# A deep weight ring loaded from two DMA queues, with eight units in rooms of later buffers

## The chip, the cores and the metric

The kernel runs on the eight cores of one Trainium2 chip. Every core runs the same program on its own 64 of the 512 tokens and reads all weights itself; nothing is exchanged between cores. The metric is the device time in microseconds of the slowest core. In the names below TensorE is PE, VectorE is DVE, ScalarE is ACT, GpSimd is POOL and SyncE is SP.

## The reference

Two layers of a streaming encoder in float32, 512 tokens of width 1024. Layer 0 is half-step SwiGLU, mLSTM mixer, half-step SwiGLU; layer 1 is half-step SwiGLU, sliding-window attention, half-step SwiGLU. Each sub-layer has an RMSNorm before and behind it:

```python
def swiglu(h, w_gate, w_up, w_down):            # 1024 -> 2816 -> 1024
    return (jax.nn.silu(h @ w_gate) * (h @ w_up)) @ w_down
for i in range(DEPTH):
    f1 = swiglu(rmsnorm(x, g[0]), ffn_w_gate[i, 0], ffn_w_up[i, 0], ffn_w_down[i, 0])
    x = x + 0.5 * rmsnorm(f1, g[1])
    hm = rmsnorm(x, g[2])
    y = mlstm_mixer(hm, ...) if i % 3 == 0 else swa_mixer(hm, ...)
    x = x + rmsnorm(y, g[3])
    f2 = swiglu(rmsnorm(x, g[4]), ffn_w_gate[i, 1], ffn_w_up[i, 1], ffn_w_down[i, 1])
    x = x + 0.5 * rmsnorm(f2, g[5])
```

## The kernel before

Weights stream from HBM in units of 512 KB (`UNIT = 1024` columns on 128 partitions). A unit of the first FFN and of the mixer lands in `raw`, a ring of four. ACT rounds it to a high part (`split_hi`, L759), DVE subtracts to get the low part (`split_lo`, L1320), and PE multiplies high by high, high by low and low by high (`three`, L2008). The parts stand in a ring of four, later six (`w_hi`, `w_lo`, `tail_hi`, `tail_lo`).

The stages in order are: first FFN (all 512 tokens), mLSTM mixer (33 units from `B_M`), FFN 0 (66 units from `B_F[0]`), FFN 1 (66 units), attention (18 units from `B_W`) and FFN 2 (66 units from `B_F[2]`). The last four units of the mixer (from `B_DEEP = B_F[0] - RING`) and everything behind them use the deep ring: 26 rooms (`FIRST_LAP`, `DEEP = 26`) that are made of buffers whose first use is over. The first lap fills each room once its buffer is free. From the second lap on unit `u` takes the room of unit `u - 26`, and SP issues its load when the low part of that unit has been made (`lo_split`). From the output projection of the attention on (`WHOLE`, the last 74 units) weights are not split: PE reads them as they are (L2014), four instructions to a unit, and a room is free when PE has used it (`unit_used`).

All loads are issued by SP, in the order of the program, each behind the wait for its room; an issue whose wait has not come true holds all issues behind it. The mixer's value projection has its second half (`M_V1`, four units) between the keys (`M_K`) and the output gate (`M_O`); `M_OUT` is the mixer's output projection.

Between stages stands a boundary. PE ends the stage, ACT squares the sums and takes a root, DVE adds to the residual `xt`, PE turns it, ACT rounds the turned blocks (`xs_hi`, L1121, k = 0 to 7), DVE makes `xs_lo` (L1874), and PE starts the next stage. ACT and DVE make splits in between, after k = 3. In the attention the probabilities of the two key heads are made one after the other (`turn_probs`, `window_values`), among the units of the output projection, and `spread_own_gain(3)` spreads a gain over partitions.

Of the kernel before, what the change touches and what calls it, by code (L numbers as in the profile page):

```python
# [29 lines left out]
P = 128  # L30
# [17 lines left out]
HEADS = 8  # L48
# [109 lines left out]

def splits_to(u):

    return min(u + 1, WHOLE[0])
# [85 lines left out]
DEEP = len(FIRST_LAP)  # L247

# [5 lines left out]
def build(nc, x_t, consts_d, pads_d, window_d, gains_d, gate_up, down, stream, out_d):  # L254
    with ExitStack() as ctx:
# [38 lines left out]
        with ExitStack() as own:  # L294
            xs_hi = sb("xs_hi", [P, KT, TQ], F32R, own)
            xs_lo = sb("xs_lo", [P, KT, TQ], F32R, own)
            with ExitStack() as mix:
                m_v = sb("m_v", [P, TT, HEADS, DV1], F32, mix)
                m_o = sb("m_o", [P, HEADS, DV], F32, mix)
# [9 lines left out]
            with ExitStack() as mix:  # L309
# [4 lines left out]
                with ExitStack() as use:  # L314
                    use.enter_context(nc.sbuf_tensor("h_tok_room", [P, 2, WIDE], F32))
                    hs_own = sb("hs_own", [P, 2, WIDE // P, CHUNK], F32, use)
# [4 lines left out]
                mix.enter_context(nc.sbuf_tensor("use_room", [P, 3, D], F32))  # L321
                at_own = sb("at_own", [P, KT, CHUNK], F32, mix)
# [103 lines left out]
        deep_landed += [sem(f"deep_landed{r}") for r in range(len(deep_landed), DEEP)]  # L426
        out_sent = sem("out_sent")
# [122 lines left out]
        def slot_of(u):  # L550

            if u < B_DEEP:
                return raw[:, u % RING, :], raw_landed[u % RING], 16 * (u // RING)
            r = (u - B_DEEP) % DEEP
            room, n = FIRST_LAP[r]
            home = (deep_x, deep_x_hi, deep_x_lo, spare, deep_mix, deep_mix, raw, deep_mix, deep_gain)[room]
            return home[:, n, :], deep_landed[r], landed_before[r] + 16 * ((u - B_DEEP) // DEEP + 1)

# [49 lines left out]
        def _(sp):  # L608
# [9 lines left out]
            def load_unit(u, src):  # L618
# [4 lines left out]
                if u < B_DEEP:  # L623
                    sp.wait_ge(lo_split, u - RING + 1)
                elif u >= B_DEEP + DEEP:
                    if u - DEEP in WHOLE:
                        sp.wait_ge(unit_used, u - DEEP + 1)
                    else:
                        sp.wait_ge(lo_split, splits_to(u - DEEP))
                else:  # L630
                    room, n = FIRST_LAP[u - B_DEEP]
# [28 lines left out]
            def load_lap(first, last):  # L660

                for v in range(B_DEEP + first, B_DEEP + last):
                    load_unit(v, stream[v - B_M])

            for u in range(B_M, B_DEEP):
# [6 lines left out]
                if u == B_M + M_K:  # L672
                    load_lap(0, 4)
                if u == B_M + M_V1:
                    load_lap(4, 8)
# [6 lines left out]
                load_unit(u, stream[u - B_M])  # L682
            load_lap(18, DEEP)
            for u in range(B_DEEP + DEEP, B_END):
# [41 lines left out]
        def _(act):  # L726
# [7 lines left out]
            def split_hi(u):  # L734
# [24 lines left out]
                act.activation(hi[:, at, cols], src[:, cols], ACT.Copy).then_inc(hi_split, 1)  # L759

# [223 lines left out]
            def out_gate(half):  # L984

                act.wait_ge(unit_used, B_M + M_O + 4 * (half + 1))
                act.wait_ge(half_rs_ready, 1)
                act.activation(m_o[:, 4 * half:4 * half + 4, :],
# [23 lines left out]
            def mlstm():  # L1012
# [32 lines left out]
                for u in range(M_Q, M_OUT - 3):  # L1045
# [5 lines left out]
                    if u == M_V1:  # L1051

                        act.activation(xs_hi[:, :, :], x_hi[:, :, LAST].bitcast(F32), ACT.Copy).then_inc(o_input_hi, 1)
# [43 lines left out]
            def keep_gain(p):  # L1097

                for h in range(2 if p < OWN_P else 1):
                    act.wait_ge(gain_spread, p + OWN_P + 1 if p >= OWN_P else 2 * p + h + 1)  # L1100
                    act.activation((tb, tc)[h][:, :], ps[:, GAIN_BANK[h], :], ACT.Copy)
# [88 lines left out]
            def tok_round(f, c):  # L1190
                e, w = NC * f + c, CHUNKS[c]
                act.wait_ge(tok_turned, e + 1)
                if f == OWN_FFN:
                    act.activation(hs_own[:, c % 2, 0:w // P, :], turned_h(c)[:, :, OWN], ACT.Copy).then_inc(tok_lo, 1)
                    return
                act.activation(hs_hi[:, c % 2, 0:w // P, :], turned_h(c)[:, :, :], ACT.Copy).then_inc(tok_hi, 1)
# [102 lines left out]
        def _(dve):  # L1299
# [457 lines left out]
            def mlstm():  # L1757
# [15 lines left out]
                for u in range(M_Q, M_OUT - 3):  # L1773
# [14 lines left out]
                    if u == M_V1:  # L1788

                        dve.tensor_copy(xs_lo[:, :, :], x_lo[:, :, LAST].bitcast(F32)).then_inc(o_input_lo, 1)  # L1790
# [127 lines left out]
            def tok_rest(f, c):  # L1918
                e, w = NC * f + c, CHUNKS[c]
                dve.wait_ge(tok_hi, e + 1)  # L1920
                blocks = slice(0, w // P)
                dve.tensor_tensor(hs_lo[:, c % 2, blocks, :], turned_h(c)[:, :, :],
# [79 lines left out]
        def _(pe):  # L2002
# [238 lines left out]
            def spread_own_gain(p):  # L2241

                n = len(POST) * KT
                for j in range(WIDE // P):
                    for h, own in enumerate(WHERE):
                        row = KT * p + WIDE // P * h + j
                        ins = pe.matmul(ps[own, GAIN_BANK[0], j * P:(j + 1) * P],
# [248 lines left out]
            def tok_ffn(f):  # L2496
# [16 lines left out]
                if f == OWN_FFN:  # L2513
                    spread_own_gain(BEFORE[f] + 1)
# [217 lines left out]
```

## Time and profile before

| what | value |
|---|---|
| time, median of 3 runs | 815.76 us (814.31 to 816.53) |
| profiled execution | 815.39 us, span of its slowest core 813.6 us |
| spans of the eight cores | 809.0 to 813.6 us, granted clock 0.995 to 0.998 |
| PE busy | 780.4 us (96%) |
| DVE, ACT busy | 585.7 us (72%), 455.8 us (56%) |
| DMA | 168.47 MB, mean 207 GB/s, nearly all on one queue (SP's, q1) |

The span is the time between the first and the last instruction of the slowest core. The share of the DMA is the mean busy share of the core's 16 DMA engines.

### The profile page before, as it was taken

The numbers are of one execution on the slowest core, as the hardware profiler recorded it, in microseconds if no ns is written. First come the engines' busy times: TensorE is split into PE (matmuls) and PEld (weight loads), VectorE is DVE, ScalarE is ACT, GpSimd is POOL, SyncE is SP. The second block draws the span as 40 slices with busy tenths as digits, with TensorE's granted clock in tenths as the row PEclk, the third lists the DMA queues.
The fourth block names the chain that finished last, engine by engine and source line by source line (L and its number), as shares of the span: only waits on it lengthen the run. The fifth ranks groups of instructions, "written<-read, shape, count | busy, mean of one in ns | idle before, by whom it ended". The sixth has DMA issues, their size and how long they took to land.

```text
span 813.6 us, 11572 instructions; the slowest of 8 cores (809.0 to 813.6 us)
## 1 busy us (share of the span) xinstructions
PE 780.4 (96%) x4353; PEld 635.4 (78%) x4353; DVE 585.7 (72%) x886; ACT 455.8 (56%) x693; POOL 3.8 (0%) x21
## 2 busy tenths in 40 slices
PE   5999899999999999999999989999999999989995
PEld 4878899999998888898788767888888888744321
DVE  4699999999998222239779778999889998822211
ACT  5554555555565222235754758988789887834212
POOL 0000000000000000000000000000000000000000
PEclk9999999999999999999999999999999999999999
DMA  8612333333342433312774889999999999999996
GB/s 210 182 53 78 88 111 103 111 104 108 106 124 79 141 94 94 116 55 88 245 215 131 261 277 307 309 344 320 340 325 337 329 327 341 319 334 313 337 326 202
DMA packets 50138, 168.47 MB, mean 207 GB/s; under 512 B 5362, under 2 KB 8730, under 8 KB 50082
## 3 DMA queue, kind: packets, MB, share of 16 engines
q1 hardware_dynamic: 50002, 167.60, 64.5%
q8 instruction: 35, 0.57, 0.3%
q14 instruction: 21, 0.17, 0.1%
q10 hardware_dynamic: 80, 0.13, 0.0%
HBM read 167.44 MB, written 0.26 MB: 206 GB/s over the span
## 4 chain that ended last, share of the span: by engine, by line
PE 77%; DVE 9%; DMA 8%; ACT 3%; issue 2%; SPq 0%; DVEq 0%; ACTq 0%
PE ps L2008 68%; PE ps L2014 5%; DMA deep_mix<-stream 2%; DMA deep_x_lo<-stream 2%; DMA raw<-stream 2%; ACT w_hi L759 1%; DVE w_lo L1320 1%; DVE w_lo L1498 1%; PE ps L2474 1%; PE ps L2237 1%; DVE xn L1437 1%; DMA consts<-consts_in 1%; DVE oc_lo L1466 1%; DVE ta L1424 0%; DVE m_e L1696 0%
## 5 line engine op out<-in xcount | busy, mean ns | idle before, releaser
L1320 DVE TENSOR_TENSOR w_lo<-raw,w_hi 128x1024 fp32r<-128x1024 f32 (+1 forms) x73 | 86.3, 1194 | 63.8 <-ACT w_hi L759 63.6
L2008 PE MATMUL ps<-oc_hi,w_hi 128*128 128x256 f32 x448 | 127.1, 284 | 2.6 <-DVE sums L1511 2.3
L2008 PE MATMUL ps<-oc_hi,w_lo 128*128 128x256 f32 x448 | 126.8, 283 | 0.0
L2008 PE MATMUL ps<-oc_lo,w_hi 128*128 128x256 f32 x448 | 126.8, 283 | 0.0
L759 ACT ACTIVATE w_hi<-raw 128x1024 fp32r<-128x1024 f32 (+1 forms) x73 | 74.4, 1031 | 65.8 <-PE ps L2008 55.5
L2008 PEld LDWEIGHTS ps<-oc_hi,w_hi 128*128 128x128 f32 x448 | 86.0, 192 | 3.6 <-DVE w_lo L1498 3.4
L2008 PEld LDWEIGHTS ps<-oc_lo,w_hi 128*128 128x128 f32 x448 | 86.0, 192 | 0.0
L2008 PEld LDWEIGHTS ps<-oc_hi,w_lo 128*128 128x128 f32 x448 | 86.0, 192 | 0.0
L2008 PE MATMUL ps<-w_hi,xs_hi 128*128 128x512 f32 (+1 forms) x180 | 72.3, 401 | 3.8 <-DVE xs_lo L1874 2.1
L2008 PE MATMUL ps<-h_hi,w_hi 128*128 128x512 f32 (+1 forms) x198 | 72.6, 367 | 0.0
L2008 PE MATMUL ps<-h_hi,w_lo 128*128 128x512 f32 (+1 forms) x198 | 72.4, 366 | 0.0
L2008 PE MATMUL ps<-h_lo,w_hi 128*128 128x512 f32 (+1 forms) x198 | 72.4, 366 | 0.0
L2008 PE MATMUL ps<-w_hi,xs_lo 128*128 128x512 f32 (+1 forms) x180 | 69.4, 386 | 0.0
L2008 PE MATMUL ps<-w_lo,xs_hi 128*128 128x512 f32 (+1 forms) x180 | 69.4, 385 | 0.0
L2008 PE MATMUL ps<-x_hi,w_hi 128*128 128x512 f32 x128 | 51.7, 404 | 10.1 <-DVE x_lo L1345 9.1
L846 ACT ACTIVATE w_hi<-t_raw 128x512 fp32r<-128x512 f32 x64 | 38.7, 630 | 30.1 <-PE ps L2008 22.6
L2008 PE MATMUL ps<-x_lo,w_hi 128*128 128x512 f32 x128 | 50.8, 397 | 0.0
L2008 PE MATMUL ps<-x_hi,w_lo 128*128 128x512 f32 x128 | 50.8, 397 | 0.0
L2008 PEld LDWEIGHTS ps<-w_hi,xs_hi 128*128 128x128 f32 x180 | 33.8, 188 | 13.0 <-DVE w_lo L1320 2.5
L1498 DVE TENSOR_TENSOR w_lo<-t_raw,w_hi 128x512 fp32r<-128x512 f32 x64 | 43.5, 683 | 0.0
L2008 PEld LDWEIGHTS ps<-h_hi,w_hi 128*128 128x128 f32 x198 | 37.3, 189 | 6.2 <-DVE h_lo L1557 0.2
L2008 PEld LDWEIGHTS ps<-h_lo,w_hi 128*128 128x128 f32 x198 | 37.3, 189 | 6.1
(355 smaller groups left out, 1659.5 us busy)
## 6 DMA issues: line engine op xcount, KB each, us to landing
raw<-stream SPq DMA_DIRECT2D x61, 512.0 KB, 8.8
deep_mix<-stream SPq DMA_DIRECT2D x50, 512.0 KB, 14.4
raw<-gate_up SPq DMA_DIRECT2D x41, 512.0 KB, 5.1
deep_x<-stream SPq DMA_DIRECT2D x36, 512.0 KB, 15.3
deep_x_hi<-stream SPq DMA_DIRECT2D x33, 512.0 KB, 16.7
deep_x_lo<-stream SPq DMA_DIRECT2D x33, 512.0 KB, 17.2
deep_gain<-stream SPq DMA_DIRECT2D x18, 512.0 KB, 15.0
spare<-stream SPq DMA_DIRECT2D x18, 512.0 KB, 15.7
```

Of the source, the lines that this page charges most:

```text
L759: act.activation(hi[:, at, cols], src[:, cols], ACT.Copy).then_inc(hi_split, 1)
L846: ins = act.activation(w_hi[:, at, cols], product_source(q, j), ACT.Copy)
L1320: dve.tensor_tensor(lo[:, at, cols], src[:, cols], hi[:, at, cols].bitcast(F32), ALU.subtract).then_inc(lo_split, 1)
L1437: dve.scalar_tensor_tensor(out=xn[:, n, k, :], in0=x[:, tile, :], scalar=consts[:, g:g + 1], in1=rs[:, :], op0=ALU.mult, op1=ALU.mult).the ...
L1466: dve.tensor_tensor(oc_lo[:, 1:5, k, :], s_raw[k % 2], oc_hi[:, 1:5, k, :].bitcast(F32), ALU.subtract).then_inc(op_lo, 1)
L1498: ins = dve.tensor_tensor(w_lo[:, at, cols], product_source(q, j), w_hi[:, at, cols].bitcast(F32), ALU.subtract)
L2008: ins = pe.matmul(dst, lhs, rhs, start=start and n == 0, stop=stop and n == 2)
L2014: ins = pe.matmul(ps[rows, bank, :], own, weight, start=start, stop=stop)
L2237: ins = pe.matmul(ps[:, GAIN_BANK[h], j * P:(j + 1) * P], ident[0:n, row:row + 1].to_broadcast([n, P]), gain_rows[:, :], start=True, stop= ...
L2474: ins = pe.transpose(ps[:, 6 + c % 2, b * P:(b + 1) * P], h_tok[:, c % 2, b * P:(b + 1) * P], ident[:, :])
```

## The change

Three things are changed.

**Rooms.** Eight units get a room of their own in buffers that are first written later. The four value units (`AHEAD`) go to `ahead_xs` (two), `ahead_o` and `sq`; SP issues them at the keys, and the gate's units then need not wait for them in `raw`. Four units of the first lap (`LATE`, offsets 12, 13, 28 and 29 from `B_DEEP`) go to `late_hs` and `late_at`, and SP issues them behind the rest of the first lap. The deep ring so reaches 30 units ahead in its first lap, and 26 again from the third on.

**Second queue.** From the second lap on every other unit (70 in all, up to those that take the room of the last split units) is issued by ACT, on its own DMA queue, behind the high split of the unit two places after the one whose room it takes, and behind a wait for that one's low split.

**Order in the attention.** The spread of the gain moves ahead of the first turn of the probabilities, and the second turn and its values come after four units of the output projection, not around the third.

```diff
+def second_queue(u):
+    return (u - B_LAP) % 2 == 1 and slot_before(u) <= WHOLE[0] - 3
...
+LATE = {12: (0, 0), 13: (0, 1), DEEP + 2: (1, 0), DEEP + 3: (1, 1)}
+LAP_AT = [n for n in range(DEEP + len(LATE)) if n not in LATE]
+B_LAP = B_DEEP + DEEP + len(LATE)
+AHEAD = [B_M + M_V1 + n for n in range(4)]
+def slot_before(u):
+    n = u - B_LAP
+    return B_DEEP + LAP_AT[n] if n < DEEP else u - DEEP
...
                 slot, landed, _ = slot_of(u)
-                if u < B_DEEP:
-                    sp.wait_ge(lo_split, u - RING + 1)
-                elif u >= B_DEEP + DEEP:
-                    if u - DEEP in WHOLE:
-                        sp.wait_ge(unit_used, u - DEEP + 1)
+                if u in AHEAD:
+                    sp.wait_ge(unit_used, B_M)
+                    if u == AHEAD[3]:
+                        sp.wait_ge(rcol_ready, 4)
+                elif u < B_DEEP:
+                    sp.wait_ge(lo_split, u - RING + 1 - (RING if u - RING in AHEAD else 0))
+                elif u >= B_LAP:
+                    if slot_before(u) in WHOLE:
+                        sp.wait_ge(unit_used, slot_before(u) + 1)
                     else:
-                        sp.wait_ge(lo_split, splits_to(u - DEEP))
+                        sp.wait_ge(lo_split, splits_to(slot_before(u)))
+                elif u - B_DEEP in LATE:
+                    sp.wait_ge(num_done, HEADS)
...
             load_lap(18, DEEP)
-            for u in range(B_DEEP + DEEP, B_END):
+            for n in LATE:
+                load_unit(B_DEEP + n, stream[B_DEEP + n - B_M])
+            for u in range(B_LAP, B_END):
+                if second_queue(u):
+                    continue
                 load_unit(u, stream[u - B_M])
...
                 act.activation(hi[:, at, cols], src[:, cols], ACT.Copy).then_inc(hi_split, 1)
+                load_behind(u - 2)
+            def load_behind(v):
+                for u in range(B_LAP, B_END):
+                    if second_queue(u) and slot_before(u) == v:
+                        slot, landed, _ = slot_of(u)
+                        act.wait_ge(lo_split, v + 1)
+                        act.dma_start(slot, stream[u - B_M]).then_inc(landed, 16)
...
+                spread_own_gain(3, 1)
                 turn_probs(0)
                 turn_queries(1)
...
                     own_out(ub + W_OUT + k, at_own[:, k, :], k == 0, k == KT - 1)
-                    if k == 1:
+                    if k == 3:
                         turn_probs(1)
-                    if k == 2:
                         window_values(1)
-                    if k == 3:
-                        spread_own_gain(3)
```

On SP's queue the end of the first lap stood as follows; the `raw` row holds the mixer's last unit in `raw` and the first lap's four units there, and `deep_gain` is the first load of the second lap.

```order
57 L650 DMA raw<-stream 128x1024 x5
58 L650 DMA deep_mix<-stream 128x1024 x4
59 L650 DMA deep_gain<-stream 128x1024 x2
60 L650 DMA deep_mix<-stream 128x1024 x2
61 L650 DMA deep_x<-stream 128x1024 x4
62 L650 DMA spare<-stream 128x1024 x2
```

The same place on SP's queue with the change:

```order
60 L692 DMA raw<-stream 128x1024 x5
61 L692 DMA deep_mix<-stream 128x1024 x4
62 L692 DMA late_hs<-stream 128x1024 x2
63 L692 DMA late_at<-stream 128x1024 x2
64 L692 DMA deep_gain<-stream 128x1024
65 L692 DMA deep_mix<-stream 128x1024
66 L692 DMA deep_x<-stream 128x1024 x2
67 L692 DMA spare<-stream 128x1024
```

Four loads stand in between, and of the second lap SP has every other one.

On ACT the boundary between FFN 0 and FFN 1 had these rows; the two rows of `xs_hi` are k = 0 to 3 and k = 4 to 7.

```order
358 L1113 ACTIVATE t_root<-y_ss,y_part 128x1
359 L759 ACTIVATE tail_hi<-deep_mix 128x1024
360 L1121 ACTIVATE xs_hi<-ps,consts 128x128 x4
361 L759 ACTIVATE tail_hi<-deep_mix 128x1024
362 L1121 ACTIVATE xs_hi<-ps,consts 128x128 x4
```

The same boundary on ACT with the change:

```order
393 L1175 ACTIVATE t_root<-y_ss,y_part 128x1
394 L810 ACTIVATE tail_hi<-raw 128x1024
395 L1183 ACTIVATE xs_hi<-ps,consts 128x128 x4
396 L810 ACTIVATE tail_hi<-raw 128x1024
397 L819 DMA deep_x_lo<-stream 128x1024
398 L1183 ACTIVATE xs_hi<-ps,consts 128x128 x4
```

A load, with its wait for a low split of DVE, now stands ahead of the second four blocks; it is the same at the boundary between FFN 1 and the attention.

On PE the end of the attention had these rows; L2556 turns probabilities, L2563 makes values, L2247 spreads the gain and L2014 is the output projection.

```order
3610 L2014 MATMUL ps<-deep_x_hi,at_own 64x512 x2
3611 L2014 MATMUL ps<-deep_x_lo,at_own 64x512 x2
3612 L2556 MATMUL ps<-ident,b_p 128x128 x4
3613 L2014 MATMUL ps<-raw,at_own 64x512 x2
3614 L2563 MATMUL ps<-b_pt,kv_tok 64x256 x2
3615 L2014 MATMUL ps<-raw,at_own 64x512 x2
3616 L2247 MATMUL ps<-gain_rows,ident 64x128 x8
3617 L2014 MATMUL ps<-raw,at_own 64x512 x4
```

The same place on PE with the change:

```order
3606 L2315 MATMUL ps<-gain_rows,ident 64x128 x8
3607 L2624 MATMUL ps<-ident,b_p 128x128 x4
...
3613 L2081 MATMUL ps<-deep_x_hi,at_own 64x512 x2
3614 L2081 MATMUL ps<-deep_x_lo,at_own 64x512 x2
3615 L2624 MATMUL ps<-ident,b_p 128x128 x4
3616 L2631 MATMUL ps<-b_pt,kv_tok 64x256 x2
3617 L2081 MATMUL ps<-deep_x_hi,at_own 64x512 x2
3618 L2081 MATMUL ps<-deep_x_lo,at_own 64x512 x2
```

Units three and four of the projection stand ahead of the second turn, and nothing stands between the turn and its values.

## Rows read from the trace of the kernel before

**Rows 1.** Busy time by stretch of the slowest core: times, engines, clock, DMA share, GB/s.

```profile
486.00:520.00 34.00, 32.28 (x160) 25.95 (x161) 29.05 (x43) 29.38 (x46) 1.63 (x6) 1.00 0.95 307
520.00:700.00 180.00, 179.73 (x854) 148.97 (x852) 163.91 (x173) 149.14 (x178) 0.00 (x0) 1.00 1.00 331
720.00:745.00 25.00, 22.17 (x120) 10.31 (x120) 4.51 (x11) 10.25 (x31) 0.00 (x0) 0.93 0.96 320
787.00:807.00 20.00, 15.23 (x74) 4.16 (x74) 2.52 (x4) 3.84 (x7) 0.00 (x0) 1.00 0.87 286
```

**Rows 2.** The chain that ended last: start us, us, what.

```profile
412.52 27.24 PE ps L2008 x120
...
535.27 16.36 PE ps L2008 x72
...
787.87 18.88 DMA deep_x_lo<-stream
```

**Rows 3.** PE's timeline in FFN 2: start, us, instruction, idle before and releaser.

```profile
776.64 1.03 PE L2014 MATMUL ps<-deep_x_hi,hs_own 128*64 128x512 f32 x4
777.50 1.03 PE L2014 MATMUL ps<-deep_x_lo,hs_own 128*64 128x512 f32 x4
...
786.02 1.08 PE L2014 MATMUL ps<-deep_mix,hs_own 128*64 128x512 f32 x4
787.54 1.08 PE L2014 MATMUL ps<-deep_mix,hs_own 128*64 128x512 f32 x4 [0.43 <-DMA deep_mix<-stream]
```

**Rows 4.** Who waited for whom, 380 to 515 us: total, times, longest.

```profile
ACT w_hi L759 <- DMA raw<-stream: 9.9, 5, 2.9
```

**Rows 5.** SP's timeline at the end of the first lap.

```profile
483.21 2.94 SPq L650 DMA_DIRECT2D deep_mix<-stream  x4
486.62 2.24 SPq L650 DMA_DIRECT2D deep_gain<-stream  x2
```

**Rows 6.** Loads of deep_x_lo, 575 to 600 us: issue ns min/median/max, issue to landing.

```profile
L650 SPq DMA_DIRECT2D deep_x_lo<-stream x4: 656/880/1048, 581.4 to 591.1; - x4
...
DMA to landing us min/median/max: 18.2/18.5/19.4
```

**Rows 7.** Loads of raw, 720 to 735 us: issue ns, issue to landing.

```profile
L650 SPq DMA_DIRECT2D raw<-stream x4: 327/328/328, 727.9 to 732.3; - x4
...
DMA to landing us min/median/max: 5.8/6.7/7.1
```

**Rows 8.** ACT's timeline at the boundary between FFN 0 and FFN 1.

```profile
599.60 1.08 ACT L759 ACTIVATE tail_hi<-deep_mix 128x1024 fp32r<-128x1024 f32 x1
601.36 0.63 ACT L1121 ACTIVATE xs_hi<-ps,consts 128x128 fp32r<-128x128 f32 x2 [0.68 <-PE ps L2421]
```

**Rows 9.** DVE's timeline at the same boundary.

```profile
600.82 1.22 DVE L1320 TENSOR_TENSOR w_lo<-raw,w_hi 128x1024 fp32r<-128x1024 f32 x1
601.95 0.60 DVE L1874 SCALAR_TENSOR_TENSOR xs_lo<-ps,consts,xs_hi 128x128 fp32r<-128x128 f32 x2
```

**Rows 10.** PE's timeline at the end of the attention.

```profile
717.55 0.66 PE L2556 MATMUL ps<-ident,b_p 128*128 128x128 f32 x4 [1.09 <-DVE b_p L1963]
...
718.89 0.65 PE L2563 MATMUL ps<-b_pt,kv_tok 128*64 128x256 f32 x4 [0.25 <-ACT b_pt L1238]
...
724.82 1.11 PE L2556 MATMUL ps<-ident,b_p 128*128 128x128 f32 x4 [2.32 <-DVE b_p L1963]
...
729.33 1.09 PE L2247 MATMUL ps<-gain_rows,ident 40*64 40x128 f32 x16
730.35 1.94 PE L2014 MATMUL ps<-raw,at_own 128*64 128x512 f32 x8
```

**Rows 11.** ACT's timeline at the end of the attention.

```profile
719.59 0.39 ACT L1243 ACTIVATE at_own<-ps 128x256 f32<-128x256 f32 x1 [0.75 <-PE ps L2563]
...
725.97 0.60 ACT L1238 ACTIVATE b_pt<-ps 128x512 f32<-128x512 f32 x1 [2.78 <-PE ps L2556]
```

**Rows 12.** ACT's one DMA issue, the store of the result: ns.

```profile
L1145 ACTq DMA_DIRECT2D out_t<-xt x1: 572/572/572, 810.4 to 810.4; - x1
```

More of the change, by code:

```diff
@@ L294, in build @@
         with ExitStack() as own:
+            with ExitStack() as use:
+                ahead_xs = sb("ahead_xs", [P, 2, UNIT], F32, use)
             xs_hi = sb("xs_hi", [P, KT, TQ], F32R, own)
@@ L298, in build @@
                 m_v = sb("m_v", [P, TT, HEADS, DV1], F32, mix)
+                with ExitStack() as use:
+                    ahead_o = sb("ahead_o", [P, UNIT], F32, use)
                 m_o = sb("m_o", [P, HEADS, DV], F32, mix)
@@ L314, in build @@
                 with ExitStack() as use:
+                    use.enter_context(nc.sbuf_tensor("late_room", [P, 2, WIDE], F32))
+                    late_hs = sb("late_hs", [P, 2, UNIT], F32, use)
+                with ExitStack() as use:
                     use.enter_context(nc.sbuf_tensor("h_tok_room", [P, 2, WIDE], F32))
@@ L321, in build @@
                 mix.enter_context(nc.sbuf_tensor("use_room", [P, 3, D], F32))
+                with ExitStack() as use:
+                    late_at = sb("late_at", [P, 2, UNIT], F32, use)
                 at_own = sb("at_own", [P, KT, CHUNK], F32, mix)
@@ L550, in slot_of @@
         def slot_of(u):
+            if u in AHEAD:
+                n = AHEAD.index(u)
+                home = (ahead_xs[:, 0, :], ahead_xs[:, 1, :], ahead_o[:, :], sq[:, :, :].rearrange("p a t -> p (a t)"))
+                return home[n], ahead_landed, 16 * len(AHEAD)
             if u < B_DEEP:
[L553 to L554 removed]
+                return raw[:, u % RING, :], raw_landed[u % RING], 16 * ((u if u < AHEAD[0] else u - RING) // RING)
+            n = u - B_DEEP
+            if n in LATE:
+                room, n = LATE[n]
+                return (late_hs, late_at)[room][:, n, :], late_landed, 16 * len(LATE)
+            lap, r = (0, LAP_AT.index(n)) if u < B_LAP else ((u - B_LAP) // DEEP + 1, (u - B_LAP) % DEEP)
             room, n = FIRST_LAP[r]
             home = (deep_x, deep_x_hi, deep_x_lo, spare, deep_mix, deep_mix, raw, deep_mix, deep_gain)[room]
[L557 removed]
+            return home[:, n, :], deep_landed[r], landed_before[r] + 16 * (lap + 1)
         def weights(u):
@@ L660, in load_lap @@
             def load_lap(first, last):
-                for v in range(B_DEEP + first, B_DEEP + last):
+                for r in range(first, last):
+                    v = B_DEEP + LAP_AT[r]
                     load_unit(v, stream[v - B_M])
@@ L673, in _ @@
                     load_lap(0, 4)
+                    for v in AHEAD[:3]:
+                        load_unit(v, stream[v - B_M])
                 if u == B_M + M_V1:
+                    load_unit(AHEAD[3], stream[AHEAD[3] - B_M])
                     load_lap(4, 8)
```

26 lines of the change are left out of this document (20 added, 6 removed).

## The prediction

> **What bounds the kernel now.** I read the busy time by stretch first, then the chain that ended last, then the timelines at the places of the change. PE is busy in nearly all of the 180 us from 520, and the DMA engines show share 1.00 beside it [rows 1]. Two things are full there, and the question is which one sets the end. A unit costs PE 16.36 / 12 = 1.36 us in the FFNs (72 instructions, six to a unit) [rows 2] and the DMA 0.524 MB / 331 GB/s = 1.58 us [rows 1]. So PE uses units up faster than they come, and lives on the lead that the ring had at the start of FFN 0. In FFN 2 a unit costs PE only 0.86 us (two units follow each other at that distance), and at 787.54 the lead is gone: PE waits for a landing for the first time [rows 3]. From there the chain is one transfer piece of 18.88 us to 806.75 [rows 2]. The end is the landing of the last unit, and PE's last unit, the square, the root and the store behind it.
>
> What would PE need if everything had landed? From 786.02 there are 14 units (74 instructions in the last stretch, less 22 of turns and the gain, plus the unit at 786.02) [rows 1, 3]: 14 x 0.86 + 2.0 for turns and the gain = 14.0 us, so 800.0 in place of 807.8. PE has 7.8 us of slack to the DMA. A gain of PE alone is worth nothing at the end, and a loss up to 7.8 us costs nothing directly; both count only as they move the times at which rooms come free. The time of the DMA's last landing is the work left divided by its rate, plus the time in which it stands idle. Its idle time is what the change can win: the share is 0.95 in the 34 us from 486, 1.00 to 700, and 0.96 in 720 to 745 [rows 1].
>
> **The value units.** They are fetched at the keys, with the engines free, and spare ACT its waits for `raw`. These are 9.9 us in five waits [rows 4], of which I put at most 3.9 on the last key unit and the first value unit. PE runs through 412.52 to 439.76 without a break meanwhile [rows 2]: 0 us. The cover is that DVE and PE, not the loads, pace this stretch. The next groups are unmoved: the fifth unit of the gate still waits in `raw` for the low split of the first, and everything behind it on SP waits with it. So nothing before 486 is filled, and I take 0. If the cover fails it is a gain of up to 3.9 us for PE, which has slack, and at most as much earlier start of the second lap.
>
> **The four late units.** SP reaches them after the `deep_mix` loads of 483.21 to 486.15, just ahead of the first load of the second lap at 486.62 [rows 5]. They put 4 x 1.58 = 6.3 us of work into the queue at that point. They can't win more than the idle time behind it: 34 x 0.05 = 1.7 us by the share, or 34 x (1 - 307/331) = 2.5 us by the rate. I take 1.7, since the lower rate at full share is slower packets. Below, nothing: the loads of the second lap are 6.3 us later in the queue, but a lap of 26 units at 1.36 us is 35 us.
>
> **The second queue.** It neither adds nor removes bytes. At share 1.00 the one queue left the engines no time to fill, so I take 0 for the rate. No row shows two busy queues, so it stays open in both directions. For the cost on ACT: 70 loads, about 61 of them in the 180 us to 700. An issue of a unit by SP took 0.33 us with little in the queue [rows 7] and ACT's own one, the store, 0.57 us [rows 12], so 20 to 35 us, against 180 - 149 = 31 us of idle time on ACT [rows 1]. It fits at the lower end even if nothing of it lies under a running split. PE is five units behind the splits, so single delays of ACT don't reach it. The waits for a low split two units back should mostly be met: DVE follows ACT closely.
>
> The exception is the boundary. Between FFN 0 and FFN 1 ACT rounds a unit at 599.60, then blocks 4 and 5 at 601.36. With the change, a wait for DVE's low split of 600.82 to 602.04 stands between, and an issue of 0.33 [rows 8, 9]: blocks 4 and 5 begin at 602.4, and DVE's `xs_lo` of them, which began at 601.95, at 602.9. Queued behind it are blocks 6 and 7 and the square of `xt`; PE waits for block 4 to go on. That is 0.95 us. The boundary to the attention has the same order: twice, 1.9 us for PE. It is hidden by PE's slack at the end, but it makes the rooms of the last laps free later.
>
> **The attention.** The gain's 1.0 us (729.33 to 730.35) moves into PE's idle 1.09 us ahead of the first turn [rows 10]. Two units move into the 2.32 us before the second turn, and both the copy and the values are now waited for. Group 0 shows what that takes: turn at 717.55, values at 718.89, the copy of the attention at 719.59 for 0.39, so 2.4 us [rows 10, 11]. For group 1 the copy starts at 725.97, 0.46 us later after its turn than there, so about 3.0 us: unit five starts at 727.8 in place of 730.35, 2.5 us earlier; units three and four are some 4.5 us earlier. Net of the boundaries PE is 0.6 us earlier behind the attention, and about 2.6 for the rooms of units three and four.
>
> **What the DMA does there.** Loads issued at 720 to 735 land after 5.8 to 7.1 us, against 18.2 to 19.4 at 575 to 600 [rows 6, 7]: the queue is nearly drained, and 25 x 0.04 = 1.0 us is idle [rows 1]. With transfers 1.7 us ahead and rooms only 0.6 us earlier, the queue gets emptier by 1.1 us. So of the 1.7 us between 0 and 1.1 is given back here; the landing times are still some units long, so I take 0.5.
>
> **Sum.** -1.7 + 0.5 = -1.2 us. Against the profiled execution that is 815.4 - 1.2 = 814.2 (span 813.6, and 1.8 around it); the median of the runs shown is 0.4 above the profiled one, so **814.5** (rounded down).
>
> The Trainium skill, in DMA: Bandwidth & Descriptors, section Issuing engines are not separate DMA queues, says that loads of SP and ACT run on the same 16 engines and interleave, so a second issuer saves only issue time. By that rule the 0 for the rate stands and the first rival is worth nothing; the share 1.00 agrees as far as one queue can show it. HBM Reference, Specifications, gives about 358 GB/s to each core of a pair; by that figure, an estimate, 331 would leave 8% of room, and the sum would end at PE's limit, about 807.
>
> **The rivals.** (1) *The second queue raises the rate.* For it: no row shows what two queues reach, and the rate is not fixed by the share, 331 GB/s at 1.00 but 307 at 0.95 [rows 1]. Against it: share 1.00. With 2%, the transfers gain 4.5 us up to 745, but the rooms of the attention stop them. They can use what is left in the queue there, some 2.5 us of the 5.8 if two units must stay in flight, plus 0.6 of earlier rooms, and 1.2 us over the last 62 us: 4.3 us, so 811.5. The limit is PE's, 7.8 + 0.6 = 8.4 us: 807.4.
>
> (2) *ACT is held by its own loads.* At 575 to 600 SP's issues take 0.66 to 1.05 us in place of 0.33, when loads take 18.5 us to land, 18.5 / 1.58 = 12 in flight [rows 6]: it looks like a full queue that holds the issuer. If the limit counts both queues, ACT's issues are held too: about 0.9 us for every two units that take PE 2.7 us. ACT's 0.83 of busy time becomes 1.16, and PE is slowed by up to 16% until the transfers set the pace. Over the 80 to 90 us in which the queue is that full it makes 13 us; the rooms of the attention then come 13 - 2.5 us late to a queue with little in it, and the end goes from 814.5 towards 823. If the limit is each queue's own, ACT holds about six and is never held. A milder form, issues of 0.57 us with waits on top, makes PE 5 us later: 5 - 2.5 - 0.6 is about +2 to +3, so 818. It turns slower from about 4 us of delay of PE before the attention.
>
> (3) *The change does nothing*: idle time behind 486 was not want of rooms, or all is given back in the attention: 815.7.
>
> **Chances.** A measurement of this kernel tells from no change what is over 0.3%, 2.4 us. The forecast with (3): 0.41, between 813.3 and 817. Rival (1), or the late units worth the full 2.5 us with all of the attention's gain kept: 0.33. Rival (2): 0.26, most of it in the mild form. The likeliest one's own range is 813.3 to 817; the range over the cases takes in (1) with more than 2% and (2) in its mild form, 810.5 to 818.5. Faster 0.33, same 0.41, slower 0.26.
>
> **What would show it.** The share from 486 to 520 at 0.99 or 1.00, and the first lap's late units landing by 495. The rate from 520 to 700 at 331, within 1%; if it is 338 or more, (1). PE's unit in the FFNs at 1.36 us, and PE reaching the attention about 1.9 us later; if ACT's issues are over 0.6 us or its waits for DVE in the FFNs add up, (2). At the boundaries a wait of ACT for a low split ahead of block 4. In the attention unit five 2.5 us earlier, and a DMA share from 720 to 745 no better than 0.96. At the end still waits for landings. I am wrong if PE is bound at the end by its own work, or if the value units move PE before 486.

## The result, and the profile after

The changed kernel takes 819.05 us (median of 6 executions, five of them at 817.75 to 820.51 and one at 858.4), the kernel before 815.06 us beside it: 4.0 us slower, ratio 1.0047, 95% interval 1.0033 to 1.0061. The prediction was 814.5 us, and faster or no change more likely than slower. Some executions, and all of the first timing below (a to d), had some cores at a mean granted clock near 0.96 or lower, with spans longer by 15 us or more: ratios, and the times in the experiments, are without them, of the profiles of a to d only stretches ahead of 500 us are used, and of q's only those ahead of 700 us.

Busy time by stretch of the slowest core after (span 817.3 us); the rows answer to [rows 1]:

```profile
486.00:520.00 34.00, 31.93 (x158) 25.30 (x157) 28.54 (x49) 27.11 (x45) 1.63 (x6) 1.00 0.92 297
520.00:700.00 180.00, 179.42 (x841) 148.30 (x840) 163.17 (x166) 149.26 (x176) 0.00 (x0) 1.00 1.00 331
720.00:745.00 25.00, 22.77 (x133) 11.47 (x133) 5.97 (x15) 11.59 (x40) 0.00 (x0) 1.00 1.00 327
787.00:807.00 20.00, 15.21 (x74) 4.00 (x70) 2.63 (x4) 4.42 (x8) 0.00 (x0) 1.00 0.99 321
```

The rate from 520 on is what it was, 331 GB/s. In the fixed window 486 to 520 the share is 0.92, since the work stands some 4 us later in it; from 490 to 524 the same core has 0.98 and 320 GB/s. At 787 the engines are full where they were at 0.87 before, for the same reason. The end is as before a run of landings. PE's timeline there, against [rows 3]:

```profile
805.24 1.08 PE L2081 MATMUL ps<-deep_x,hs_own 128*64 128x512 f32 x4 [0.71 <-DMA deep_x<-stream]
808.36 3.37 PE L2081 MATMUL ps<-deep_x,hs_own 128*64 128x512 f32 x8 [2.04 <-DMA deep_x<-stream]
```

The 4 us come from an earlier place. The chain that ended last has a piece at the keys that it did not have before (its 120 instructions stand at 412.52 in [rows 2] and at 416.85 here):

```profile
396.41 10.50 DMA raw<-stream
...
408.62 7.35 PE ps L2075 x24
...
416.85 27.24 PE ps L2075 x120
```

Finer stretches there, first before, then after (columns as in [rows 1]):

```profile
400.00:410.00 10.00, 9.42 (x41) 7.37 (x40) 7.10 (x7) 8.98 (x12) 0.00 (x0) 1.00 0.70 189
410.00:420.00 10.00, 10.00 (x50) 8.35 (x49) 7.13 (x13) 6.99 (x9) 0.00 (x0) 1.00 0.91 304
420.00:430.00 10.00, 10.00 (x46) 8.28 (x45) 9.72 (x14) 2.13 (x3) 0.00 (x0) 1.00 0.24 65
430.00:440.00 10.00, 10.00 (x47) 8.05 (x45) 9.68 (x16) 4.32 (x6) 0.00 (x0) 1.00 0.33 112
```

```profile
400.00:410.00 10.00, 5.77 (x24) 4.31 (x23) 5.47 (x6) 6.56 (x10) 0.00 (x0) 0.97 1.00 332
410.00:420.00 10.00, 10.00 (x44) 8.20 (x43) 3.75 (x8) 7.56 (x9) 0.00 (x0) 0.86 1.01 346
430.00:440.00 10.00, 10.00 (x46) 8.28 (x45) 9.68 (x14) 4.32 (x6) 0.00 (x0) 1.00 0.00 0
```

PE is busy 5.77 us of ten where it was busy 9.42, and the DMA is full there at 332 GB/s. SP's timeline says with what; first before, then after:

```profile
386.37 0.91 SPq L650 DMA_DIRECT2D deep_mix<-stream  x2
392.39 10.22 SPq L650 DMA_DIRECT2D raw<-stream  x4
```

```profile
386.03 1.58 SPq L692 DMA_DIRECT2D deep_mix<-stream  x2
387.65 1.77 SPq L692 DMA_DIRECT2D ahead_xs<-stream  x2
389.47 0.51 SPq L692 DMA_DIRECT2D ahead_o<-stream  x1
391.51 10.19 SPq L692 DMA_DIRECT2D raw<-stream  x4
```

Four loads of `deep_gain` and `deep_mix` were on their way already; now three value units stand behind them, and the key units, which are needed first, behind these. Of the loads of `raw` from 386 to 406 the median time to landing was 5.2 us before and is 11.3 us after. ACT and PE on the core after:

```profile
403.67 1.06 ACT L810 ACTIVATE w_hi<-raw 128x1024 fp32r<-128x1024 f32 x1 [3.33 <-DMA raw<-stream]
```

```profile
408.62 0.50 PE L2075 MATMUL ps<-x_hi,w_hi 128*128 128x512 f32 x1 [4.23 <-ACT m_v L1017]
...
409.47 0.63 PE L2075 MATMUL ps<-x_hi,w_hi 128*128 128x512 f32 x1
409.89 0.63 PE L2075 MATMUL ps<-x_hi,w_lo 128*128 128x512 f32 x1
```

ACT waits for a key unit, and DVE and PE behind it; PE stands 4.23 us where the same instruction waited 0.58 before:

```profile
405.88 0.50 PE L2008 MATMUL ps<-x_hi,w_hi 128*128 128x512 f32 x1 [0.58 <-ACT m_v L957]
```

Then the clock falls. PE had idled 4.2 us; 0.85 us after it starts again its matmuls come 0.42 us apart instead of 0.23, as at 1.2 GHz, for 3 us, and the granted clock from 410 to 420 is 0.86. The 24 matmuls behind the stall, which took 7.35 us in the chain above, took 5.76 before:

```profile
405.88 5.76 PE ps L2008 x24
```

So this core loses 4.23 - 0.58 = 3.65 us by the stall and 1.6 us by the clock, 5.2 us in all. On core 6 of the same profile the clock stayed at 1.00 behind a stall of 3.24 us:

```profile
406.82 0.50 PE L2075 MATMUL ps<-x_hi,w_hi 128*128 128x512 f32 x1 [3.24 <-ACT m_v L1017]
```

Two rows of DVE measure the stretch, first before (12.8 us), then after (18.1 us on this core):

```profile
399.72 0.68 DVE L1771 TENSOR_TENSOR m_e<-ps,m_e 40x512 f32<-40x512 f32 x1 [2.44 <-ACT m_e L1044]
...
412.56 0.69 DVE L1672 COPY m_sc<-ps 128x512 f32<-128x512 f32 x1 [3.43 <-PE ps L2335]
```

```profile
398.81 0.68 DVE L1835 TENSOR_TENSOR m_e<-ps,m_e 40x512 f32<-40x512 f32 x1 [2.42 <-ACT m_e L1105]
...
416.88 0.69 DVE L1736 COPY m_sc<-ps 128x512 f32<-128x512 f32 x1 [6.11 <-PE ps L2403]
```

Over all cores, DVE's first copy of `m_sc` comes 12.8 us after its gates' first operation before, on each of the eight, and 15.5 to 18.1 us after, median 17.1: **4.3 us lost**. The least is core 6's: 2.7 us, which is its longer stall alone (3.24 against 0.58). PE's stall has a median of 3.2 us over the cores, 2.7 more than before; the rest goes with the clock, which fell on the other seven. From that copy to the end of a core it is 399.6 us before and 399.4 after (medians). In these profiles everything else in the change comes to -0.2 us.

### The profile page after: what moved, and what is told of

Read it like the earlier page. It is cut to its first block, busy times and chain, and to the rows that moved or that the text cites. A ratio compares the mean times of both kernels' runs of the same rounds, so it can differ in the third digit from the quotient of the medians.

```text
span 817.3 us, 11576 instructions; the slowest of 8 cores (810.1 to 817.3 us)
## 1 busy us (share of the span) xinstructions
PE 781.0 (96%) x4353; PEld 636.0 (78%) x4353; DVE 585.8 (72%) x886; ACT 455.6 (56%) x693; POOL 3.8 (0%) x21
## 4 chain that ended last, share of the span: by engine, by line
PE 78%; DVE 10%; DMA 6%; ACT 3%; issue 3%; SPq 0%; ACTq 0%; DVEq 0%
PE ps L2075 67%; PE ps L2081 6%; DMA raw<-stream 3%; DMA deep_x<-stream 2%; DVE w_lo L1384 1%; DVE w_lo L1562 1%; PE ps L2542 1%; ACT w_hi L810 1%; PE ps L2304 1%; DVE xn L1501 1%; DMA consts<-consts_in 1%; DVE xt L1903 1%; DVE xs_lo L1939 1%; DVE oc_lo L1530 1%; DVE ta L1488 0%
## 5 line engine op out<-in xcount | busy, mean ns | idle before, releaser
L1384 DVE TENSOR_TENSOR w_lo<-raw,w_hi 128x1024 fp32r<-128x1024 f32 (+1 forms) x69 | 81.6, 1191 | 64.1 <-ACT w_hi L810 63.4
L810 ACT ACTIVATE w_hi<-raw 128x1024 fp32r<-128x1024 f32 (+1 forms) x69 | 70.3, 1030 | 64.3 <-PE ps L2075 56.8
L2075 PEld LDWEIGHTS ps<-h_hi,w_lo 128*128 128x128 f32 x198 | 37.4, 189 | 5.9
```

What stands on the lines that cost most here:

```text
L1384: dve.tensor_tensor(lo[:, at, cols], src[:, cols], hi[:, at, cols].bitcast(F32), ALU.subtract).then_inc(lo_split, 1)
L2075: ins = pe.matmul(dst, lhs, rhs, start=start and n == 0, stop=stop and n == 2)
```

## The experiments

Each kernel differs from before or after by the lines shown; e, i, j and k are the changed kernel with its other parts switched off. One table has what the runs gave. "Time" is the median of the executions counted, "ratio" is to the kernel before timed beside it. "Stretch" is from DVE's gates to its first copy of `m_sc`; "last split" is from there to ACT's last `w_hi` split, in the attention; both are medians over the eight cores. GB/s are means over the cores, one profile each.

```
kernel                                time     ratio (95%)             stretch last split 486-520 520-700 720-745
before                                813.6 to 814.8  1                 12.8    293.0    296     331     313
after                                 818.93   1.0047 (1.0033-1.0061)  17.1    295.2    318     331     300
e  value units alone                  819.00   1.0055 (1.0042-1.0068)  17.3    292.4    289     330     330
k  second queue alone                 817.02   1.0028 (1.0017-1.0040)  12.8    296.1    289     330     303
m  the same, lag of four              817.73   1.0037 (1.0023-1.0050)  12.8    292.6    276     330     330
q  m, from the third lap              813.70   0.9995 (0.9966-1.0024)  12.8    292.4    295     332     -
i  late units alone                   813.33   0.9986 (0.9977-0.9996)  12.8    292.7    327     330     302
j  attention's order alone            814.68   0.9998 (0.9988-1.0007)  12.8    292.4    296     331     325
g  late units + order                 812.63   0.9979 (0.9966-0.9992)  12.8    292.6    325     331     329
o  g again                            812.34   0.9970 (0.9956-0.9983)  12.8    292.1    324     330     327
f  g + second queue                   813.86   0.9992 (0.9982-1.0002)  12.8    295.2    323     330     300
l  g + second queue, lag of four      813.32   0.9984 (0.9974-0.9993)  12.8    292.8    326     330     326
p  l again                            813.28   0.9983 (0.9970-0.9997)  12.8    292.6    325     329     329
h  f + value units behind the keys    814.09   0.9989 (0.9977-1.0002)  12.8    295.9    326     329     305
n  f + value units, two ahead         815.27   1.0003 (0.9987-1.0019)  13.8    295.0    326     330     300
r  g + value units, three ahead       814.51   1.0006 (0.9979-1.0032)  15.0    292.4    324     332     321
```

**The value units, alone and left out (a, b; timed again as e, f).** e is the kernel before with `AHEAD`, its rooms and its waits. f is the changed kernel with

```diff
-AHEAD = [B_M + M_V1 + n for n in range(4)]
+AHEAD = []
```

> The kernel before with one part of the change alone: the four value units in rooms of later buffers, three of them issued ahead of the key units' loads. Theory A: three units of 1.58 us stand ahead of the key units in the queue and make ACT and PE wait once, 4.3 us between the gates' first operation on DVE (m_e from ps,m_e) and its first copy of m_sc (12.8 us before, 17.1 in the median core after), and nothing gives it back before the end: about 819.5, +4 to +5 over the kernel before. Rival B: the changed kernel's loss comes from the second queue or the late units, and the value units only move a wait that PE's slack of 7.8 us at the end hides: no change, 815 to 816, although the stretch is longer.

> The changed kernel without that part: the value units go through raw as before, while the late units, the second queue and the attention's new order stay. Theory A: the stretch of the keys is 12.8 us again and the rest of the change is worth what the prediction's sum gave, -1.2, or less: 814 to 815.5. Rival B: still about 819, since the loss comes from the second queue or the late units.

> The same kernel as the first (the kernel before with the value units' part alone), repeated, since its first timing fell among runs at lower clocks in which single cores differed by 20 us. Theory A: +4 us over the kernel before (+0.5%), 819 to 820. Rival B: within 1 us of it.

> The changed kernel without the value units' part, repeated for the same reason. Theory A with the prediction's sum: -0.3 to -1.5 us against the kernel before. Rival B: +3 to +4.

Alone they cost 4.5 us (1.0055), and without them the rest is at 0.9992, with an interval that holds 1. The stretch was 17.3 us with them and 12.8 without; in a and b 17.3 and 12.8 too. Rival B is refuted. The core that ended last in e shows the waits (who waited for whom, 385 to 425 us: total, times, longest):

```profile
PE ps L2071 <- ACT m_v L1017: 3.0, 1, 3.0
ACT w_hi L810 <- DMA raw<-stream: 2.6, 2, 2.3
```

**How many, and where (c, d; d again as h; n).** In c, n and h the loop takes one, two or none of them ahead of the keys, and the rest go with the fourth:

```diff
-                    for v in AHEAD[:3]:
+                    for v in AHEAD[:1]:
                         load_unit(v, stream[v - B_M])
                 if u == B_M + M_V1:
-                    load_unit(AHEAD[3], stream[AHEAD[3] - B_M])
+                    for v in AHEAD[1:]:
+                        load_unit(v, stream[v - B_M])
```

> The changed kernel with one value unit ahead of the key units' loads in place of three; the other three are issued behind them with the fourth. A dose. Theory A: the delay goes with the units in the queue, so 1.58 us at most instead of 4.7, and the first 0.5 to 1 us of it may be hidden: the stretch from the gates to m_sc 13.3 to 14.5 us, the time 1 to 2 us above that of the kernel without this part, 815.5 to 817. Theory C: what costs is not the queue's order but the waits added on ACT and DVE (for the low split of the value units) or SP's wait for rcol: then one or three make no difference and it stays at 819.

> The changed kernel with all four value units in their new rooms, but issued behind the key units' loads. Theory A: stretch 12.8 us or a little less, as the value units no longer wait for rooms of raw: 814 to 815.5, the same as without the part or up to 0.5 better. Theory C (the added waits): still 819.

> The changed kernel with all four value units issued behind the key units' loads, repeated. The stretch from the gates to m_sc was 12.8 us in its first profile, against 17.1 with three of them ahead, but four of its cores came 1.8 to 2.2 us later to the first FFN. So: the cost of the value units' part falls from 4 to 5 us to between 0 and 2 us against the kernel without it; 814 to 817.

> The changed kernel with two value units ahead of the key units' loads, the third point of the dose: the stretch from the gates to m_sc was 12.8 us with none, 12.8 to 13.8 with one, 17.1 with three. If each further unit of 1.58 us delays the key units by its own length once a slack of about one unit is used up: 14 to 15.5 us, and 815.5 to 817 in all. If the third alone costs (its issue holds SP until the key units' rooms are long free): 13 us and 814 to 815.

The stretch is 12.8 us with none ahead, 12.8 on seven cores of c and 13.8 on one, 12.8 to 18.0 with median 13.8 for two, and 17.1 for three. The added waits (theory C) are all still in d and h, and the stretch is 12.8 us there in the median: what costs is the place in the queue. One unit is hidden, two add 1.0 us and three 4.3. So the third adds 3.3 us, more than its own 1.58, and I had expected it to rise more evenly. The clock is part of it: it fell on two cores of n, those with stretches of 15.6 and 18.0 us, and on seven of the changed kernel. In time the two-ahead kernel lies 0.9 us above f by the ratios and 1.4 us by the medians, with intervals that overlap. Issued behind the keys the four units bring nothing against f (813.86 and 814.09). On the slowest core of h ACT no longer waits for `raw` between 385 and 425 us, where it did for 3.9 us before, but it waits for a value unit instead:

```profile
ACT w_hi L809 <- DMA sq<-stream: 2.2, 1, 2.2
```

ACT's waits for loads are 1.7 us less, and the stretch is no shorter. This fits DVE and PE as what paces it, as the prediction had it for that part. The times of a to d (845.9, 839.5, 841.1 and 843.6 us against 842.2) are not used.

**The other parts alone (i, j, k) and together (g, o).** i is the kernel before with `LATE` and its rooms, j with the attention's order, k with `second_queue` and `load_behind`; g and o are f with

```diff
-    return (u - B_LAP) % 2 == 1 and slot_before(u) <= WHOLE[0] - 3
+    return False
```

> The kernel before with the four late units alone (all loads on SP's queue, value units through raw, the attention in its old order). They fill the idle time behind 486: the DMA share from 486 to 520 goes to 0.99 or 1.00. If that is what made the kernel with late units and the new order 1.7 us faster: 813 to 813.5 here too, and the new order is worth nothing. If the attention gives it back without the new order, since the rooms of its units come free no earlier: 814 to 815, with a share from 720 to 745 below 0.96.

> The kernel before with the attention's new order alone. The prediction put unit five 2.5 us earlier and units three and four 4.5 us, with some 1.0 us of idle DMA at 720 to 745 to be filled. If the order is worth something by itself: share 0.98 to 1.00 there, and 0.5 to 1.0 us faster than the kernel before, 813.6 to 814.1. If it only keeps what the late units win: within 0.3 us of the kernel before.

> The kernel before with every other unit loaded from ScalarE's queue from the second lap on, and nothing else. The theory now: the second queue gives no rate (329 to 332 GB/s from 520 to 700) and brings PE 2 to 3 us later to the attention, by waits at the boundaries; rooms of the attention's units come free later and the queue drains at 720 to 745 (300 GB/s or less there): 0.7 to 2 us slower than the kernel before, 815.3 to 816.6. Rival: it costs only together with the other parts, and alone it is within 0.3 us of the kernel before.

> The changed kernel without the value units' part and with all loads on SP's queue: the late units and the attention's new order alone. If the second queue is worth nothing, as the prediction took it, and its two boundary waits of about 1.8 us on ACT are hidden: the same as the kernel with the second queue within 0.5 us. If the second queue costs (rival 2, mild form): 1 to 2 us faster than with it. If it gains rate (rival 1): 2 us or more slower than with it.

> Late units and the attention's new order, all loads on SP's queue, once more and now beside the same with the second queue at a lag of four. Before: 0.9979 (0.9966 to 0.9992). Expected again: 0.997 to 0.999.

The late units fill the idle time behind 486 as the prediction said. The core that ended last in i (columns as in [rows 1]):

```profile
486.00:520.00 34.00, 33.20 (x165) 26.72 (x164) 29.46 (x41) 30.74 (x46) 1.63 (x6) 1.00 0.99 328
...
720.00:745.00 25.00, 22.96 (x122) 10.32 (x122) 4.94 (x10) 9.96 (x26) 0.00 (x0) 0.93 0.98 296
```

On average it is 327 GB/s against 296: 34 x 31 / 331 = 3.2 us of transfers done earlier. Of these 1.1 us reaches the end by the ratio, 1.5 by the medians. At 720 to 745 the average falls to 302 against 313, 0.8 us given back; the rest, about 1 us, is not tied to a row, and 0.8 of it could be the rate of 330.0 against 331.4 from 520 to 700, which no experiment separates from chance. The order of the attention is worth nothing alone (0.9998). With the late units it keeps the queue busy at 720 to 745 (329 and 327), and the two together are 1.7 and 2.4 us faster by the ratios. This is the quickest version measured. The core that ended last in g:

```profile
486.00:520.00 34.00, 33.17 (x165) 26.67 (x164) 29.16 (x41) 30.91 (x46) 1.64 (x6) 1.00 0.99 322
...
720.00:745.00 25.00, 23.05 (x118) 9.63 (x116) 5.64 (x11) 11.91 (x31) 0.00 (x0) 1.00 1.00 329
```

The second queue alone costs 2.2 us, and 1.1 us on top of g, there with intervals that overlap.

**What it is in the second queue (l, again as p; m; q).** My theory was the two boundary waits. After, ACT's timeline at the boundary between FFN 0 and FFN 1, against [rows 8]:

```profile
602.73 1.08 ACT L810 ACTIVATE tail_hi<-raw 128x1024 fp32r<-128x1024 f32 x1
605.20 0.33 ACTq L819 DMA_DIRECT2D deep_x_lo<-stream  x1
605.58 1.14 ACT L1183 ACTIVATE xs_hi<-ps,consts 128x128 fp32r<-128x128 f32 x4 [1.78 <-DVE w_lo L1384]
```

A lag of four takes them away (l and p are f with it, m is k with it), and q adds `u >= B_LAP + DEEP` to m's condition:

```diff
-    return (u - B_LAP) % 2 == 1 and slot_before(u) <= WHOLE[0] - 3
+    return (u - B_LAP) % 2 == 1 and slot_before(u) <= WHOLE[0] - 5
...
-                load_behind(u - 2)
+                load_behind(u - 4)
```

> The changed kernel without the value units' part, in which ScalarE loads a unit four splits behind the one whose room it takes, not two: its wait for the low split is then long over, at the boundaries too. If the cost of the second queue (about 1.1 us, from the kernel with late units and the new order with it and without it) is the boundary waits: it goes, 812.5 to 813.2, and PE reaches the last split before the attention 2 us earlier. If it is the time of the issues on ScalarE itself, or that loads are issued later than from SP: 813.9 or more, no better than with a lag of two.

> The kernel before with the second queue alone, its loads four splits behind instead of two, so that the boundary waits are gone. The second queue alone with a lag of two stood at 1.0028 of the kernel before (1.0017 to 1.0040). If its cost is the boundary waits: 0.999 to 1.001, with 325 GB/s or more at 720 to 745. If it is something else that a second issuer does (issues on ScalarE, an order of landing that does not fit the order of use): still 1.002 to 1.003.

> The same with the second queue at a lag of four, once more, in the same call as the kernel without a second queue. If the second queue without its boundary waits is worth exactly nothing, the two agree within 0.5 us; if its loads still cost something, this one is 0.5 to 1.5 us slower.

> The kernel before with the second queue alone, at a lag of four, but only from the third lap of the ring on; SP loads the whole second lap. The boundary waits are out as the cause: with a lag of four they were gone, and the second queue alone still stood at 1.0037. Theory now: a load in ScalarE's stream goes out only when ScalarE reaches it; where the queue is short, behind 486, this was up to 7 us after its room was free, and the DMA moved 276 GB/s there against 296. From the third lap on the queue is full and the lateness is hidden: 0.999 to 1.001, with 293 GB/s or more at 486 to 520. Rival: a second issuer costs in itself, in rate or in an order of landing that does not fit the order of use: still 1.002 to 1.004.

The waits and their effect went: the last split came 3.5 us earlier (292.6 against 296.1), and 720 to 745 rose from 303 to 330 GB/s. The time did not follow: 1.0037 alone, no better than 1.0028. The theory that the waits are the whole cost is refuted. Something took the place of their cost: from 486 to 520 m moves 276 GB/s, k 289, before 296. A load in ACT's stream goes out when ACT comes to it. Core 3 of m, first DVE, then ACT, then SP; the low splits of `deep_mix` end at 490.7:

```profile
488.37 2.36 DVE L1375 TENSOR_TENSOR w_lo<-deep_mix,w_hi 128x1024 fp32r<-128x1024 f32 x2 [0.34 <-ACT w_hi L805]
```

```profile
489.58 0.41 ACTq L814 DMA_DIRECT2D deep_gain<-stream  x1
...
497.24 0.34 ACTq L814 DMA_DIRECT2D deep_mix<-stream  x1
...
502.90 0.36 ACTq L814 DMA_DIRECT2D deep_x<-stream  x1
```

```profile
489.62 0.33 SPq L690 DMA_DIRECT2D deep_mix<-stream  x1
491.89 8.23 SPq L690 DMA_DIRECT2D deep_x<-stream  x2
```

SP issues its load of `deep_mix` at 489.62, while the second of that pair, ACT's, goes out at 497.24, 6.5 us after its room was free, and the engines run dry soon behind (the same core before had a share of 0.69 and 251 GB/s there):

```profile
500.00:505.00 5.00, 4.33 (x19) 3.11 (x18) 4.46 (x9) 4.10 (x9) 0.00 (x0) 1.00 0.38 112
```

Over the eight cores the lost 20 GB/s are 34 x 20 / 331 = 2.1 us. If the second queue starts with the third lap (q), 486 to 520 is at 295 again and the time at 0.9995: no cost is seen, but the interval, 0.9966 to 1.0024, is wide and touches that of m. So the runs fit loads that go out late where the queue is short, in two places: with a lag of two, 0.7 us at 486 and 0.8 us at 720 (313 to 303); with four, 2.1 us at 486 and a gain of 1.3 us at 720. These sums, 1.5 and 0.8 us, are short of the measured 2.2 and 3.0 us, so this is not shown to be the whole cause. A part of what is left may be rate: from 520 to 700 k and m are at 329.5 and 330.0 against 331.4, which is 1.0 and 0.8 us. The profiles with a second queue from the second lap average 329.7 there and the seven without one 330.7, which is 0.5 us; that is one profile each, and chance is not excluded. With the late units in the queue the loss at 486 is hidden (323 to 326 GB/s in f, l, p); l and p are 0.5 and 0.6 us below f, and p is 0.9 us above o, timed beside it, with intervals that overlap.

**Do the parts add up (r).** r is the changed kernel with `return False` in `second_queue`.

> The changed kernel with all loads on SP's queue: value units (three ahead of the keys), late units and the attention's new order. If the value units' cost adds to the rest without loss, it is the kernel without them, 812.6, and 4.3 us: 816.9, or 1.0025. If part of the delay is absorbed when the transfers behind it are not held by a second queue: 814.5 to 816.

814.5 us by the medians, 1.9 and 2.2 us above g and o (2.2 and 2.9 by the ratios), where 4.3 was written for no loss won back; the interval, 0.9979 to 1.0032, holds both answers. The profile, whose time of 814.26 is close to the median, has a stretch of 15.0 us in the median and 395.3 us from there to the end, against 397.5 in g: 2.2 us lost and 2.2 won back. So with one queue and the late units a loss at the keys need not reach the end whole; how much does stays open. r and after differ by the second queue alone, by 3.3 us by the ratios, from two timings and with r's interval of about 2 us to either side.

## Why the prediction was wrong, point by point

**The value units: the step that failed.** It took 0 us for PE and let a failing cover be only a gain. It asked who waits for the value units, not what is queued behind their loads. Sized in its own way, three units of 1.58 us are 4.7 us of work ahead of the keys, and the measured stretch is 4.3 us longer. That the two are so close is partly luck: PE's stall grew by 2.7 us in the median, and the fallen clock, which no such sum holds, gave the rest. It then would have been wrong a second time: its 7.8 us of slack to the DMA hold for PE alone, at the end. From 430 to 440 nothing is left that has a room, and the DMA stands at 0.00 (0.33 before). SP waits there for DVE's work behind `m_sc` (385 to 486 us: total, times, longest), and the next load of `raw` goes out at 445.85 before and 450.16 after:

```profile
SPq L692 <- DVE tb L1712: 29.9, 1, 29.9
```

```profile
445.85 2.07 SPq L650 DMA_DIRECT2D raw<-stream  x2
```

```profile
450.16 2.06 SPq L692 DMA_DIRECT2D raw<-stream  x2
```

So a stall of PE ahead of this point moves the DMA too. e shows it: from `m_sc` to the end 399.6 us with the value units, 399.6 before, and none of the 4.5 us is hidden. That the value units move PE before 486, one of its signs of being wrong, is what happened, though not in the direction it had in mind.

**The late units: right in kind, too small, and the landing time wrong.** The share of 0.99 came in i, g and f. The gain was priced at 1.7 us by the share and capped at 2.5 by the rate of the slowest core; it is 3.2 us of transfers on average, and 1.1 us in the end alone, 1.7 to 2.4 with the new order. They don't land by 495: in f they are issued from 485.76 and take 14.6 and 17.7 us.

**The second queue's rate: right.** 0 was taken; the rate is 329 to 332 GB/s in every kernel of the table, with and without, and 338 was the sign of rival (1), which is refuted. By the Trainium skill (DMA: Bandwidth & Descriptors, Issuing engines are not separate DMA queues) a second issuer saves only issue time. For the rate the traces agree; the time does not, as k is 2.2 us slower. ACT's 70 issues take 0.33 to 0.39 us in the changed kernel, so rival (2) in its full form, a held issuer, is refuted too.

**The boundaries: the wait was right, "hidden" is in doubt.** ACT waits twice for 1.8 us, and block 4 begins late, as said. The last split comes 3.1 us later with the second queue (296.1 against 293.0), where 1.9 us was predicted. PE's waits for `xs_lo` at the boundaries grow by 1.3 us of it (2.1 us before, 3.4 in k, on core 0 from 480 to 715 us); the rest is not tied to a row. That delay shows at 720 to 745 as 303 GB/s. What the waits cost in time is not clear of noise: l, without them, is 0.5 us below f. Rival (2)'s mild form has the right place and sign: +2 to +3 us were written, 2.2 us measured alone. But it needed 4 us of delay of PE, and 3.1 us was enough; late issue at 486 takes a part that no rival named, and the rest is open, as said above.

**The attention: right in kind, a little low.** From the first turn to the fifth unit it was 12.8 us in [rows 10]; after:

```profile
722.48 0.66 PE L2624 MATMUL ps<-ident,b_p 128*128 128x128 f32 x4
...
729.38 0.66 PE L2624 MATMUL ps<-ident,b_p 128*128 128x128 f32 x4 [0.23 <-DVE b_p L2030]
...
731.86 1.08 PE L2081 MATMUL ps<-deep_x_hi,at_own 128*64 128x512 f32 x4 [0.48 <-ACT at_own L1307]
```

Now it is 9.4 us: unit five is 3.4 us earlier, against 2.5. The share of no better than 0.96 from 720 to 745 held on average in the changed kernel, 0.93 over the eight cores, though the core that ended last has 1.00; with one queue (g) it is 0.99.

**The sum.** -1.2 us was given for the whole. Without the value units it is -0.7 us (0.9992), made of a gain of 1.7 to 2.4 (g, o) and a cost of the second queue of 1.1, which the sum had at 0: that it comes near -1.2 is in part luck. The whole is +4.0, and 819.05 lies 0.55 us above the range.

## What to carry to other kernels

A load that is issued earlier can delay those issued behind it on a busy queue, here two or three units of 1.58 us each by enough to stall PE. Before one is moved ahead, list what follows it in the queue up to the time at which the engines were idle anyway, and ask which of these is needed first. Spare rooms pay where the engines are idle for want of rooms, and the filling units go last. Slack of an engine at the end need not cover a stall ahead of a point at which the DMA waits for its rooms: ask where the DMA last stands empty, and count every stall ahead of that in full as long as nothing shows that it is won back. Add what a fallen clock costs behind it. And a load put into the stream of a computing engine goes out when that engine gets there; where the queue is short, look how late that is.

## What the runs showed of the hardware

Two queues moved no more than one, 329 to 332 GB/s a core with all eight streaming. Behind a stall of 4.2 us TensorE's clock was at 1.2 GHz for 3 us, so that 3.65 us of longer stall cost 5.2 us; on core 6 of the same profile it stayed at 2.4 GHz behind 3.2 us, and the loss was the stall's alone. Core 6 of e was at 1.2 GHz for 3 us behind a stall of only 1.85 us:

```profile
405.49 0.74 PE L2071 MATMUL ps<-x_hi,w_hi 128*128 128x512 f32 x1 [1.85 <-ACT m_v L1017]
```

So in these profiles the length of a stall does not tell whether the clock falls. That the parts are not additive is not shown: by the ratios 4.5, 2.3, -1.1 and -0.2 us alone make 5.5 and the whole is 3.8, but the intervals of the five together leave about 2 us either way (an estimate from them).
